# A diffusion block on eight cores: convolution taps over three engines, an earlier mean, constant TensorE products in waits

## The chip, the cores and the metric

The kernel runs on all 8 NeuronCores of one Trainium2 chip (two dies, cores 0 to 3 and 4 to 7). Each core computes 128 of the 1024 tokens. The metric is the device time of the slowest core in microseconds, median of several runs.

## The reference, cut to what matters

Two layers work on x (1024 tokens, 1024 channels): layer 0 is differential attention, layer 1 a Conformer convolution module. The change lies in the end of layer 0 (its layer norm) and in layer 1.

```python
def conformer_conv_mixer(h, w_in, dw_w, dw_b, ln_g, ln_b, w_out):
    a, g, z = jnp.split(h @ w_in, 3, axis=-1)
    y = a * jax.nn.sigmoid(g)
    y = depthwise_conv_centered(y, dw_w, dw_b)          # 31 taps per channel
    y = jax.nn.silu(layer_norm(y, ln_g, ln_b))
    return (y * jax.nn.silu(z)) @ w_out
...
        h = x * (1 + scale[:, None, :]) + shift[:, None, :]
...
            out = seq_mixer(kind, j, h)
...
        x = layer_norm(DEEPNORM_ALPHA * x + gate[:, None, :] * out, ln_g[i], ln_b[i])
```

## The kernel before

Channels lie on the 128 partitions, in KT = 8 tiles of 128 channels; tokens lie along the free axis. A core holds OWN = 128 tokens, and WIN = 158 with PAD = 15 neighbours on either side for the convolution. All is float32, so a matmul is two passes in the trace. The order of work on each engine is written out by hand, in `attention` and then `conformer`; each engine's list runs in order, and semaphores link them. Line numbers here are those of the kernel before.

`conformer` goes through these stages:

- Output product of the attention, residual (L1479), and layer norm 1. The mean over channels, which lie on partitions, is a matmul with the constant matrix mean_w (`average`, L1152). To shorten the end of a norm, the mean of the first four tiles (a "half" mean) is taken early and its double subtracted from the data (`off_pivot`, L1452). Then `variance` (L1461 to L1466, VectorE), a square root (ScalarE), a reciprocal (VectorE), `centre_pair` (L1469, VectorE, two tiles each), `centre_half` (L1402, GpSimd, tiles 4 to 7) and `spread` (L1474, scaling, VectorE).
- ScalarE makes h1 (L1310), TensorE the input products of layer 1 (`step`, L1149): for each tile t the value and the gate ("ag", two weight units of 8 matmuls of 158 columns), and z (8 matmuls of 128 columns). The list ORDER sets their order. "half" in it is the mean over convolution tiles 0 to 3.
- For each tile: `sigmoid(t)` on ScalarE (L1323), `mask(t)` on GpSimd (L1410, zeroes what lies outside the sequence), `glu(t)` on VectorE, which makes y (L1541), then the 31 tap products into prod: 15 by one VectorE instruction (L1555) and 16 by ScalarE, one instruction a tap (L1340, L1343). VectorE sums them (L1568). y, sig and prod have two buffers each. From tile 4 on a 32nd term, -2 times the half mean, lies in SLOT (L1353). GATES tells after which tap of which tile ScalarE takes the sigmoid of a z tile (L1316), SIGMOID_AFTER where it takes the next tile's sigmoid. GpSimd also makes x1 (L1419), the scaled residual for the end, eight instructions behind mask 0.
- Layer norm 2 over the convolution, with means and squares on TensorE (`deviation`, `square`, L1152), SiLU on ScalarE (L1366), the product with z on VectorE (L1590, even tiles) and GpSimd (L1427, odd tiles), the output product (L1149 from 503.88 us), residual (L1606), layer norm 3, final scaling on three engines, and eight stores.

SyncE issues the weight units (512 KB each) into a ring of ten, each as soon as TensorE has used the unit ten places before it.

## Time and profile before

| | |
|---|---|
| median of 3 runs | 528.63 us (528.03 to 530.26) |
| profiled execution | 533.58 us, span of its slowest core (core 2) 531.8 us; the others 519.8 to 531.5 |
| busy share of core 2's span | TensorE 89%, VectorE 66%, ScalarE 48%, GpSimd 28% |
| attention and its output product | to about 429 us |
| layer norm 1 | 429 to 434 us |
| convolution stage | 434 to 498 us |
| layer norm 2 | 498 to 504 us |
| output product, layer norm 3, end | 504 to 532 us |

Times of rows are microseconds from the start of the span on core 2. In a timeline a row gives start, length, engine, line, operation, output and inputs, shapes, and in brackets the engine's idle time before it and who ended it. Rows of equal instructions in succession are merged (xcount), and their length runs from the first start to the last end. "PEclk" is the TensorE clock that was granted, as a share of 2.4 GHz.

### The profile page before, as it was taken

To read this page: it belongs to the slowest core of one execution; us is meant where nothing else is said; L and a number is where in the kernel's file an instruction comes from. 1 tells how busy PE (TensorE), PEld (TensorE's weight loads), DVE (VectorE), ACT (ScalarE), POOL (GpSimd) and SP (SyncE) were. 2 spreads that over 40 slices of the span, in tenths; PEclk is the share of its full clock that TensorE was granted. 3 is DMA by queue.
4 is the path that set the end of the run, shared out by engine and by line. 5 is a ranking of instruction groups with operands and counts; after the bars stand their busy time and mean duration, and the time that the engine had idled before them with its cause. 6 is when DMAs were issued, how large, how long until landed. Compare 5 with 4: busy or idle time off the path is not lost.

```text
span 531.8 us, 7922 instructions; the slowest of 8 cores (519.8 to 531.8 us)
## 1 busy us (share of the span) xinstructions
PE 475.7 (89%) x3140; PEld 441.1 (83%) x3140; DVE 349.4 (66%) x452; ACT 257.8 (48%) x475; POOL 149.9 (28%) x108
## 2 busy tenths in 40 slices
PE   2388999998799999999999999999999969996293
PEld 2388989988789988988978988988989969996292
DVE  0336447368686657887876877874862545999944
ACT  2555653324643443463453463453465147888522
POOL 1666454005053201432402433402203124001113
PEclk9996778888688889999999999999999989999587
DMA  6897782035345112218313217111118977884001
GB/s 207 285 295 225 237 288 82 25 98 156 118 143 173 41 52 108 88 36 247 108 39 120 71 50 247 71 39 41 41 41 238 315 259 223 252 244 154 0 2 39
DMA packets 21205, 73.09 MB, mean 137 GB/s; under 512 B 2736, under 2 KB 4144, under 8 KB 21040
## 3 DMA queue, kind: packets, MB, share of 16 engines
q1 hardware_dynamic: 21168, 72.58, 43.1%
q8 instruction: 25, 0.41, 0.3%
q14 instruction: 12, 0.10, 0.1%
HBM read 72.05 MB, written 0.52 MB: 136 GB/s over the span
## 4 chain that ended last, share of the span: by engine, by line
PE 67%; DVE 11%; issue 7%; POOL 6%; DMA 4%; ACT 4%; SPq 0%; POOLq 0%; DVEq 0%; ACTq 0%
PE keep_ps L306 20%; PE keep_ps L297 16%; PE keep_ps L1149 13%; PE keep_ps L336 6%; PE keep_ps L314 4%; PE keep_ps L368 3%; DMA at_unit<-in_w_shift 3%; POOL at_straight L777 2%; PE keep_ps L357 2%; DVE cf_conv L1568 2%; DMA at_unit<-in_w_scale 2%; DVE at_prob L846 1%; POOL at_turned L777 1%; POOL at_prob L756 1%; DVE at_weight L840 1%
## 5 line engine op out<-in xcount | busy, mean ns | idle before, releaser
L306 PE MATMUL keep_ps<-at_wv_hi,at_h_hi 128*128 128x256 f32 x320 | 94.2, 294 | 0.0
L306 PE MATMUL keep_ps<-at_wv_lo,at_h_hi 128*128 128x256 f32 x320 | 93.0, 290 | 0.0
L306 PE MATMUL keep_ps<-at_wv_hi,at_h_lo 128*128 128x256 f32 x320 | 92.8, 290 | 0.0
L831 DVE TENSOR_REDUCE at_peak<-keep_ps 79x1 f32<-79x1280 f32 x32 | 47.5, 1486 | 48.3 <-PE keep_ps L336 48.3
L627 ACT ACTIVATE at_prob<-keep_ps,at_peak 79x1280 f32<-79x1280 f32 x28 | 37.2, 1327 | 82.9 <-DVE at_peak L831 46.3
L756 POOL TENSOR_SCALAR at_prob<-at_prob,at_weight 79x1280 f32<-79x1280 f32 x16 | 21.3, 1333 | 173.5 <-DVE at_weight L840 173.1
L306 PEld LDWEIGHTS keep_ps<-at_wv_hi,at_h_lo 128*128 128x128 f32 x320 | 64.9, 203 | 0.0
L306 PEld LDWEIGHTS keep_ps<-at_wv_hi,at_h_hi 128*128 128x128 f32 x320 | 64.2, 201 | 0.7
L306 PEld LDWEIGHTS keep_ps<-at_wv_lo,at_h_hi 128*128 128x128 f32 x320 | 64.2, 201 | 0.0
L1149 PE MATMUL keep_ps<-cf_h,cf_unit 128*128 128x158 f32 (+1 forms) x384 | 50.8, 296 | 4.1 <-ACT cf_h L1310 4.1
L297 PE MATMUL keep_ps<-at_h_hi,at_wk_hi 128*128 128x512 f32 (+1 forms) x192 | 52.8, 387 | 1.8 <-DVE at_h_lo L819 1.8
L1149 PEld LDWEIGHTS keep_ps<-cf_h,cf_unit 128*128 128x128 f32 x384 | 50.5, 195 | 4.3 <-issue 4.3
L297 PE MATMUL keep_ps<-at_h_lo,at_wk_hi 128*128 128x512 f32 (+1 forms) x192 | 51.7, 381 | 0.0
L297 PE MATMUL keep_ps<-at_h_hi,at_wk_lo 128*128 128x512 f32 (+1 forms) x192 | 51.2, 378 | 0.0
L814 DVE SCALAR_TENSOR_TENSOR at_straight<-at_unit,at_row_c 128x1024 f32<-128x1024 f32 x32 | 39.8, 1244 | 4.1 <-DMA at_unit<-in_mod_t 3.7
L314 PE MATMUL keep_ps<-at_h_win,at_unit 128*128 128x158 f32 x256 | 40.5, 318 | 1.8 <-ACT keep_og L661 1.8
L436 PE MATMUL keep_ps<-at_c_cols,at_unit 128*128 128x2 f32 x128 | 22.2, 304 | 20.5 <-DMA at_unit<-in_w_scale 20.5
L314 PEld LDWEIGHTS keep_ps<-at_h_win,at_unit 128*128 128x128 f32 x256 | 38.6, 206 | 2.1 <-ACT keep_og L661 2.0
L297 PEld LDWEIGHTS keep_ps<-at_h_lo,at_wk_hi 128*128 128x128 f32 x192 | 34.9, 208 | 6.0
L297 PEld LDWEIGHTS keep_ps<-at_h_hi,at_wk_hi 128*128 128x128 f32 x192 | 34.7, 207 | 6.2 <-issue 2.1
L297 PEld LDWEIGHTS keep_ps<-at_h_hi,at_wk_lo 128*128 128x128 f32 x192 | 34.8, 207 | 6.0
L1343 ACT ACTIVATE cf_prod<-cf_y,cf_taps 128x128 f32<-128x128 f32 x120 | 39.7, 492 | 0.0
(189 smaller groups left out, 901.5 us busy)
## 6 DMA issues: line engine op xcount, KB each, us to landing
cf_unit<-in_w_f SPq DMA_DIRECT2D x40, 512.0 KB, 6.5
at_unit<-in_mod_t SPq DMA_DIRECT2D x32, 512.0 KB, 6.0
at_unit<-in_w_f SPq DMA_DIRECT2D x16, 512.0 KB, 3.8
st_xs<-in_x_t SPq DMA_DIRECT2D x8, 640.0 KB, 8.2
at_unit<-in_w_scale SPq DMA_DIRECT2D x8, 512.0 KB, 6.9
at_unit<-in_w_shift SPq DMA_DIRECT2D x8, 512.0 KB, 6.6
at_kv_raw<-in_w_k SPq DMA_DIRECT2D x8, 512.0 KB, 6.1
at_kv_raw<-in_w_v SPq DMA_DIRECT2D x8, 512.0 KB, 5.3
```

The source lines that it names most:

```text
L297: last = nc.tensor.matmul(ps[:, bank, 0:n], wt[:, w], h[:, kt, at:at + n], start=(kt == 0 and part == 0), stop=(kt == KT - 1 and part == 2))
L306: last = nc.tensor.matmul(out, h[:, kt, tok], w[:, kt // 4, cols], start=(kt == 0 and part == 0), stop=(kt == KT - 1 and part == 2))
L314: last = nc.tensor.matmul(out, unit_tile(u)[:, kt * P:(kt + 1) * P], src[:, kt, :], start=kt == 0, stop=kt == KT - 1)
L336: last = nc.tensor.matmul(ps[0:QROWS, bank, 0:n], q[:, mp, rows], k_s[:, mp, at:at + n], start=first, stop=not first)
L368: last = nc.tensor.matmul(ps[:, 7, 0:WIN], v[:, v_slot(g // 2, key), cols], a_t[:, tg % 2, k * WIN:(k + 1) * WIN], start=key == 0, stop=ke ...
L436: last = nc.tensor.matmul(scale_psum(kt), unit_tile(("first", kt, 1))[:, n * P:(n + 1) * P], c_cols[:, n, :], start=n == 0, stop=n == KT - 1)
L627: nc.scalar.activation(prob[0:QROWS, buf, :], ps[0:QROWS, 0:3, :].rearrange("p b n -> p (b n)")[:, 0:LT], ACT.Exp, bias=peak[0:QROWS, s:s ...
L756: nc.gpsimd.tensor_scalar(prob[0:QROWS, 1 + i, :], prob[0:QROWS, 1 + i, :], weight[0:QROWS, i:i + 1], 1.0, ALU.mult, ALU.mult).then_inc(sc ...
L814: nc.vector.scalar_tensor_tensor(out=straight[:], in0=unit_tile(("mod", n)), scalar=1.0, in1=row_c, op0=ALU.mult, op1=ALU.mult, accum_out= ...
L831: nc.vector.tensor_reduce(peak[0:QROWS, s:s + 1], ps[0:QROWS, bank:bank + 3, :].rearrange("p b n -> p (b n)")[:, 0:LT], AX.X, ALU.max, neg ...
L1149: return nc.tensor.matmul(to, weights(u, kt), src[:, kt, :], start=kt == 0, stop=kt == KT - 1)
L1343: nc.scalar.activation(term, window, ACT.Copy, scale=taps[:, t, k:k + 1]).then_inc(prod_done, 1)
```

## The change

- Taps are divided in three: VectorE 0 to 7, GpSimd 8 to 17 (one instruction for ten taps), ScalarE 18 to 30. The VectorE and GpSimd products are written by one helper, `tap_product`. The reduction and y wait for the new semaphore pool_done as well.
- GpSimd's list: behind mask 0 comes, for each tile, the tap product, the next mask and, for tiles 0 to 3, two of the eight x1 instructions.
- ScalarE's places for sigmoids move to lower tap numbers (SIGMOID_AFTER, GATES).
- In ORDER the half mean moves from behind the products of tile 6 to ahead of them.
- TensorE gets constant products (`keep_warm`, mean_w by mean_w into a bank that is free): 14 behind the last square of layer norm 1, 8 and 14 ahead of the squares and means of the last convolution tiles, 14 behind the last square of layer norm 2. Nobody reads what they make.
- `centre_half` waits for the square root where it waited for the mean and the squares, in all three norms.

```diff
-    TAPS_ACT = 16
-    TAPS_DVE = CONF_KW - TAPS_ACT
+    TAPS_DVE, TAPS_POOL = 8, 10
+    FIRST_ACT = TAPS_DVE + TAPS_POOL
+    TAPS_ACT = CONF_KW - FIRST_ACT
-    SIGMOID_AFTER = 10
+    SIGMOID_AFTER = 8
...
-    for t in range(3):
+    for t in range(2):
         ORDER += [("z", t), ("ag", 4 + t)]
-    ORDER += [("half", 0), ("z", 3), ("ag", KT - 1)] + [("z", t) for t in range(4, KT)]
+    ORDER += [("z", 2), ("half", 0), ("ag", KT - 2), ("z", 3), ("ag", KT - 1)] + [("z", t) for t in range(4, KT)]
...
-    GATES = {3: {8: 0}, 5: {8: 1}, 6: {1: 2, 5: 3, 8: 4}, 7: {2: 5, 6: 6, 10: 7}}
+    GATES = {3: {6: 0}, 5: {6: 1}, 6: {1: 2, 4: 3, 7: 4}, 7: {2: 5, 5: 6, 8: 7}}
...
+    WARM_NORM, WARM_CONV = 14, (0, 8, 14)
...
+        def tap_product(engine, t, first, taps_n):
+
+            row = y[:, t % 2, first:first + OWN]
+            windows = bass.AP(row.tensor, row.offset, [row.ap[0], [1, OWN], [1, taps_n]])
+            return engine.tensor_mul(prod[:, t % 2, :, first:first + taps_n], windows,
+                                     taps[:, t, first:first + taps_n].unsqueeze(1).broadcast_to([P, OWN, taps_n]))
...
+        def keep_warm(times, bank):
+
+            for _ in range(times):
+                nc.tensor.matmul(ps[:, bank, 0:P], mean_w[:], mean_w[:], start=True, stop=True)
...
         average(ps[:, 6, 0:WIN], sq[:, KT - 1, :], False, True).then_inc(var_ready, 1)
+        keep_warm(WARM_NORM, 7)
...
-        for kt in range(HALF + 1, KT - 1):
+        for kt, times in zip(range(HALF + 1, KT - 1), WARM_CONV):
+            keep_warm(times, 6)
             square(kt - 1)
             deviation(kt)
+        keep_warm(WARM_CONV[-1], 6)
         square(KT - 2)
         deviation(KT - 1).then_inc(cshift_ready, 1)
         square(KT - 1).then_inc(cvar_ready, 1)
+        keep_warm(WARM_NORM, 6)
...
-        def centre_half(x, by, n, shifted, squared, done):
-
-            pool.wait_ge(shifted, 1)
-            pool.wait_ge(squared, 5)
+        def centre_half(x, by, n, root, done):
+
+            pool.wait_ge(root, 1)
...
-        for kt in range(KT):
-            nc.gpsimd.tensor_scalar(x1[:, kt, :], res[:, kt, CENTRE], cols[:, AGAIN, kt:kt + 1],
-                                    cols[:, ABIAS, kt:kt + 1], ALU.mult, ALU.add).then_inc(x1_done, 1)
-        for t in range(1, KT):
-            mask(t)
-        centre_half(conv, own_shift, OWN, cshift_done, csq_done, ccentred_pool)
+        for t in range(KT):
+            pool.wait_ge(glu_done, t + 1)
+            if t >= 2:
+
+                pool.wait_ge(conv_done, t - 1)
+            tap_product(nc.gpsimd, t, TAPS_DVE, TAPS_POOL).then_inc(pool_done, 1)
+            if t + 1 < KT:
+                mask(t + 1)
+            if t < HALF:
+                for kt in (2 * t, 2 * t + 1):
+                    nc.gpsimd.tensor_scalar(x1[:, kt, :], res[:, kt, CENTRE], cols[:, AGAIN, kt:kt + 1],
+                                            cols[:, ABIAS, kt:kt + 1], ALU.mult, ALU.add).then_inc(x1_done, 1)
+        centre_half(conv, own_shift, OWN, cstd_done, ccentred_pool)
...
             dve.wait_ge(prod_done, (ct + 1) * TAPS_ACT)
+            dve.wait_ge(pool_done, ct + 1)
```

TensorE's order, in the kernel before, from z tile 2 to the squares of the first tiles (cf_h is h1, cf_unit the weights, cf_conv the convolution, cf_csq its squares):

```order
L1149 MATMUL keep_ps<-cf_h,cf_unit 128x128 x8
L1149 MATMUL keep_ps<-cf_h,cf_unit 128x158 x16
L1152 MATMUL keep_ps<-cf_conv,cf_mean_w 128x128 x4
L1149 MATMUL keep_ps<-cf_h,cf_unit 128x128 x8
L1149 MATMUL keep_ps<-cf_h,cf_unit 128x158 x16
L1149 MATMUL keep_ps<-cf_h,cf_unit 128x128 x32
L1152 MATMUL keep_ps<-cf_conv,cf_mean_w 128x128
L1152 MATMUL keep_ps<-cf_csq,cf_mean_w 128x128 x5
```

The same stretch in the changed kernel, and one group further:

```order
L1158 MATMUL keep_ps<-cf_h,cf_unit 128x128 x8
L1161 MATMUL keep_ps<-cf_conv,cf_mean_w 128x128 x4
L1158 MATMUL keep_ps<-cf_h,cf_unit 128x158 x16
L1158 MATMUL keep_ps<-cf_h,cf_unit 128x128 x8
L1158 MATMUL keep_ps<-cf_h,cf_unit 128x158 x16
L1158 MATMUL keep_ps<-cf_h,cf_unit 128x128 x32
L1161 MATMUL keep_ps<-cf_conv,cf_mean_w 128x128
L1161 MATMUL keep_ps<-cf_csq,cf_mean_w 128x128 x5
L1161 MATMUL keep_ps<-cf_conv,cf_mean_w 128x128
L1166 MATMUL keep_ps<-cf_mean_w 128x128 x8
L1161 MATMUL keep_ps<-cf_csq,cf_mean_w 128x128
L1161 MATMUL keep_ps<-cf_conv,cf_mean_w 128x128
```

The four mean products moved from behind the 16 matmuls of tile 6 to ahead of them, so tile 6, z tile 3, tile 7 and z tiles 4 to 7 stand behind them now. The constant products (L1166) are new among the last means and squares; two more groups of 14 follow.

GpSimd's order in the convolution stage before (cf_sig is masked, cf_x is x1):

```order
L1410 TENSOR_TENSOR cf_sig<-cf_sig,cf_edge 128x2x15
L1419 TENSOR_SCALAR cf_x<-keep_work,cf_cols 128x128 x8
L1410 TENSOR_TENSOR cf_sig<-cf_sig,cf_edge 128x2x15 x7
L1402 TENSOR_TENSOR cf_conv<-cf_conv,cf_shift 128x512
L1427 TENSOR_TENSOR cf_conv<-cf_conv,cf_z_s 128x128 x4
```

and the first two tiles of it in the changed kernel:

```order
L1427 TENSOR_TENSOR cf_sig<-cf_sig,cf_edge 128x2x15
L1116 TENSOR_TENSOR cf_prod<-cf_y,cf_taps 128x128x10
L1427 TENSOR_TENSOR cf_sig<-cf_sig,cf_edge 128x2x15
L1445 TENSOR_SCALAR cf_x<-keep_work,cf_cols 128x128 x2
L1116 TENSOR_TENSOR cf_prod<-cf_y,cf_taps 128x128x10
L1427 TENSOR_TENSOR cf_sig<-cf_sig,cf_edge 128x2x15
L1445 TENSOR_SCALAR cf_x<-keep_work,cf_cols 128x128 x2
```

A product of ten taps now stands ahead of every mask from the second on, and the x1 instructions come in pairs behind four of the masks.

## Rows read from the trace of the kernel before

**Rows 1.** Page, its first line and the chain that ended last, by engine:

```profile
span 531.8 us, 7922 instructions; the slowest of 8 cores (519.8 to 531.8 us)
...
PE 67%; DVE 11%; issue 7%; POOL 6%; DMA 4%; ACT 4%; SPq 0%; POOLq 0%; DVEq 0%; ACTq 0%
```

**Rows 2.** Timeline of VectorE (DVE) in the convolution stage:

```profile
441.06 0.32 DVE L1541 TENSOR_TENSOR cf_y<-keep_ps,cf_sig 128x158 f32<-128x158 f32 x1 [5.84 <-POOL cf_sig L1410]
441.42 2.16 DVE L1555 TENSOR_TENSOR cf_prod<-cf_y,cf_taps 128x1920 f32<-128x1920 f32 x1
446.63 0.32 DVE L1541 TENSOR_TENSOR cf_y<-keep_ps,cf_sig 128x158 f32<-128x158 f32 x1 [3.05 <-POOL cf_sig L1410]
...
453.36 4.28 DVE L1568 TENSOR_REDUCE cf_conv<-cf_prod 128x128 f32<-128x3968 f32 x1
...
484.60 2.15 DVE L1555 TENSOR_TENSOR cf_prod<-cf_y,cf_taps 128x1920 f32<-128x1920 f32 x1
486.88 0.32 DVE L1541 TENSOR_TENSOR cf_y<-keep_ps,cf_sig 128x158 f32<-128x158 f32 x1
...
493.68 4.42 DVE L1568 TENSOR_REDUCE cf_conv<-cf_prod 128x128 f32<-128x4096 f32 x1
```

**Rows 3.** Timeline of ScalarE (ACT), first sigmoid and tile 1:

```profile
440.28 0.30 ACT L1323 ACTIVATE cf_sig<-keep_ps 128x158 f32<-128x158 f32 x1 [3.25 <-PE keep_ps L1149]
...
447.41 3.13 ACT L1343 ACTIVATE cf_prod<-cf_y,cf_taps 128x128 f32<-128x128 f32 x10
450.33 0.33 ACT L1323 ACTIVATE cf_sig<-keep_ps 128x158 f32<-128x158 f32 x1
```

**Rows 4.** Timeline of TensorE (PE), 420 to 522 us:

```profile
420.82 7.70 PE L1149 MATMUL keep_ps<-keep_og,cf_unit 128*128 128x158 f32 x56
...
434.04 37.43 PE L1149 MATMUL keep_ps<-cf_h,cf_unit 128*128 128x158 f32 x272 [4.13 <-ACT cf_h L1310]
471.30 1.05 PE L1152 MATMUL keep_ps<-cf_conv,cf_mean_w 128*128 128x128 f32 x8
...
514.92 6.42 PE L1149 MATMUL keep_ps<-cf_conv,cf_unit 128*128 128x128 f32 x56
```

**Rows 5.** Windows: busy us (instructions) by engine, granted clock, DMA share, GB/s:

```profile
429.90:434.00 4.10, 0.00 (x1) 0.00 (x0) 3.96 (x8) 2.54 (x5) 1.54 (x1) 1.00 1.00 408
434.20:437.60 3.40, 3.40 (x14) 3.40 (x14) 1.02 (x3) 2.67 (x7) 0.00 (x0) 0.50 0.21 81
...
503.80:509.20 5.40, 5.32 (x25) 5.35 (x26) 2.29 (x7) 3.87 (x8) 1.86 (x4) 0.50 0.00 0
```

**Rows 6.** Groups by line and form, GpSimd: xcount | busy us, mean ns:

```profile
L745 POOL TENSOR_TENSOR at_wk_lo<-at_kv_raw,at_wk_hi 128x1024 fp32r<-128x1024 f32 x8 | 20.4, 2551 | 2.2 <-ACT at_wk_hi L549 2.2
```

**Rows 7.** Timelines of VectorE and GpSimd in and after the norms:

```profile
430.53 1.34 DVE L1469 TENSOR_TENSOR keep_work<-keep_work,cf_shift 128x316 f32<-128x316 f32 x1
...
433.43 0.48 DVE L1469 TENSOR_TENSOR keep_work<-keep_work,cf_shift 128x316 f32<-128x316 f32 x1
...
498.99 0.29 DVE L1461 COPY cf_shift<-keep_ps 128x128 f32<-128x128 f32 x1 [0.56 <-PE keep_ps L1152]
...
502.24 0.49 DVE L1474 TENSOR_TENSOR cf_conv<-cf_conv,cf_rstd 128x128 f32<-128x128 f32 x2
...
510.14 0.61 DVE L1606 SCALAR_TENSOR_TENSOR cf_last_row<-keep_ps,keep_mod,cf_x 128x128 f32<-128x128 f32 x2 [3.95 <-PE keep_ps L1149]
...
499.36 1.37 POOL L1402 TENSOR_TENSOR cf_conv<-cf_conv,cf_shift 128x512 f32<-128x512 f32 x1 [12.51 <-DVE cf_shift L1461]
...
506.26 0.45 POOL L1427 TENSOR_TENSOR cf_conv<-cf_conv,cf_z_s 128x128 f32<-128x128 f32 x1 [0.22 <-ACT cf_conv L1366]
```

**Rows 8.** Timeline of GpSimd in the convolution stage:

```profile
440.96 2.86 POOL L1419 TENSOR_SCALAR cf_x<-keep_work,cf_cols 128x128 f32<-128x128 f32 x2
...
450.74 0.25 POOL L1410 TENSOR_TENSOR cf_sig<-cf_sig,cf_edge 128x30 f32<-128x30 f32 x1 [4.14 <-ACT cf_sig L1323]
...
484.78 2.07 POOL L1410 TENSOR_TENSOR cf_sig<-cf_sig,cf_edge 128x30 f32<-128x30 f32 x1 [7.63 <-ACT cf_sig L1323]
```

## What the change does to the time

> **What bounds the kernel now.** I read the page first: the span of core 2, the slowest core, and the chain of waits, in which TensorE holds two thirds and VectorE comes second [rows 1]. The change touches nothing before the last sum of squares of the first layer norm (about 429.9 us), so all of it is decided in the last 102 us. I then went through the timelines of the five engines from there.
>
> The convolution is bound by VectorE. For each of eight tiles it makes y (L1541), multiplies 15 taps (L1555, 2.15 us) and reduces 31 or 32 terms (L1568, 4.28 or 4.42 us) [rows 2]. From the y of tile 1 (446.63) to that of tile 7 (486.88) are 40.25 us for six rounds, nearly all of it VectorE's own work. ScalarE's ten taps take 2.92 us from first start to next instruction (447.41 to 450.33, 0.293 each) [rows 3], so its 16 taps and a sigmoid come to some 5.2 us of a 6.5 us round: it waits. GpSimd is almost idle. TensorE starts the input products at 434.04 and works without a gap to the squares, yet needs only 0.269 us a matmul of 158 columns (56 passes, two a matmul, in 7.70 us less the last one's tail of 0.16) and 0.224 of 128 columns (56 passes in 6.42 less 0.16) [rows 4]; its results lie ready, save at the start.
>
> Around it TensorE bounds. After the 4.1 us without matmuls in layer norm 1 the granted clock falls from 1.00 to 0.50 (1.2 GHz) for 3.4 us, and 7 matmuls go through where 12 or 13 would; after the long waits for the last convolution tiles the clock is 0.50 still in 503.80 to 509.20, where 25 passes take 5.40 us, 0.43 us a matmul instead of 0.224 [rows 5].
>
> **Part 1, taps 8, 10, 13.** VectorE: the 15-tap product is 1920 elements in 2.15 us. At that row's slope (some 2.07 us to the next start, 1.04 ns an element plus 0.07) 8 taps step in 1.14 us: 0.93 less a round. Six rounds after the y of tile 1 give 5.6 us, the last tile's product 0.9 more. ScalarE: three taps fewer, 0.88 us; at some 4.3 us a tile it stays behind VectorE's new 5.6.
>
> GpSimd's ten taps are an instruction form the trace lacks: 1280 elements, two inputs, runs of ten. Nearest in size is its product of 128x1024, 2551 ns [rows 6]; with the 512-wide one of 1.37 us [rows 7] the slope is 2.3 ns an element, so 3.15 us. The upper bound comes from the mask of 2 rows of 15: 0.25 us [rows 8] against 0.15 fixed plus 0.07 for its elements leaves up to 0.026 us for a row, 3.3 us for 128 rows, so 6.5 us. I take 3.15, since those bigger instructions also have rows of 128 to 1024 with no visible step at a row. The Trainium skill, "GPSIMD Engine Reference", section 3, advises VectorE for elementwise work, two-input GpSimd work being about 2.6 cycles an element at 1.2 GHz; by that page 1280 elements would be an estimated 2.8 us plus dispatch, and the sum here would be the same, since it hides.
>
> What hides it: VectorE does y(t+1), then the 4.2 us reduction of tile t; GpSimd starts on y(t+1) at once (0.09 us after it), ends about 3.6 us after that y began and adds the mask by 3.8. The two may overlap, since the mask at 450.74 took 0.25 us in the middle of a reduction. But GpSimd and a VectorE product of two SBUF operands exclude each other: of two x1 instructions at 440.96 (2.86 us for the pair, a VectorE product of 2.16 inside it, so 0.35 to 0.45 each by themselves) the second stood still until the product of 441.42 had ended, and the mask at 484.78 took 2.07 us beside the product of 484.60 [rows 2, 8]. The Trainium skill, "SBUF — State Buffer", section "Who interferes with whom", has the same rule, with tensor_reduce free of it; the rows agree on both.
>
> So three losses and a gain. In tiles 1 to 3 the two x1 instructions behind each GpSimd product and mask reach into VectorE's next product, which starts 4.43 us after y: one running instruction at most, 0.3 each, 0.9 in all. The stall of 0.2 at tile 7's mask goes. At the start VectorE's product (first at the lock, 0.04 against 0.09 us after y) and then GpSimd's 3.15 stand in a row before mask 1: y(1) comes 4.95 us after y(0), against 5.57 (441.06 to 446.63), where eight x1 stood before that mask: 0.6 gained.
>
> **Part 2, mean of four tiles before tile 6.** With faster rounds the reduction of tile 3 ends near 466.2 (it began y(4) + 0.24). TensorE, one tile pair earlier at the mean, gets there near 465.1 and waits 1.1 us; ready at 466.6, ScalarE's two -2 mean writes are done by 467.3, just before reduction 4 wants them (467.5). At its old place, after tile 6 (L1152 at 471.30 [rows 4]), the mean would come near 469.9 and VectorE would stand 2.7 us. Queued behind the waiting TensorE are tile 6, z 3, tile 7 and z 4 to 7: their ends become 470.9, 472.7, 477.0, 478.8 and so on to 484.2. ScalarE's fourth gate now stands at tap 7 of tile 6 and is reached at 476.9, so it waits until 478.9, and behind it are sigmoid 7, mask 7 and y(7): y(7) 0.8 late, and reduction 6 another 0.6 late for tile 6's last taps. This is TensorE becoming the bound for a moment; 1.4 us.
>
> **Part 3, constant products.** Norm 1: 14 x 0.224 = 3.1 us, 429.9 to 433.0, in a gap to 434.04; nothing queues behind them. What is left of the gap is 1 us, and I take the clock as kept: the first 16 matmuls go in 4.3 us instead of 6.05 (434.04 to 440.1, sigmoid at 440.28 [rows 3]), 1.75 gained. Convolution: TensorE's products end at 484.2, mean and squares so far at 486.1, then 8 products (1.8), a square and a mean, 14 products (3.1) to about 491.5, while the last reduction ends near 491.1. Behind them wait square 6 and the mean over tile 7: the mean is ready some 1.25 us after the reduction, against 0.88 now (498.11 to 498.99 [rows 2, 7]): 0.4 lost, although at full clock. Then 14 more to 495.5; the first output product is wanted about 496.8. Output products: from the first scaling of conv to the first residual are now 7.9 us (502.24 to 510.14), but GpSimd's last gated tile begins 4.0 us after that scaling (506.26) and ends at 4.45 [rows 7]; two matmuls at full clock and the hand-over end at 5.05. 2.85 gained.
>
> **Part 4, centre_half waits for the root.** GpSimd's subtraction of four tiles starts when the mean is there and locks VectorE's centre_pair out: 1.34 us at 430.53 against 0.48 at 433.43 [rows 7]. Moved behind the square root, it runs beside the reciprocal (one input, no lock) and reaches into the first scaling. Reciprocal plus scaling come earlier by 0.15 in norm 1 (subtraction 1.54), 0.4 in norm 2 (1.37) and 0.1 in the last norm; its result is wanted only by the fourth scaling.
>
> **Sum** for core 2: -0.15 (norm 1) -1.75 (first products) -0.6 (y 1) -5.6 (rounds) -0.2 +0.9 (lock) +0.8 (gate wait) -0.9 (last product) +0.6 (late taps) +0.4 (queued means) -0.4 (norm 2) -2.85 (output) -0.1 = -9.85. The profiled execution took 533.6 with a span of 531.8; it was 5 us over the median of 528.63, but the stretches I use run at a granted 1.00 or 0.50 here, and no other, so I subtract from the median: 528.6 - 9.9 = **518.7 us**.
>
> **Rivals.**
> A, small rows are dear on GpSimd in part: at 4.4 us a product (1.0 us for 128 rows) VectorE's product waits for the lock, a round is the product + 1.75 = 6.15 us instead of 5.6 and some of my losses vanish in it: about 521.5. For: the mask row leaves room. Against: it is no more than 0.01 to 0.03 us.
> B, the clock falls although the products run: the waits left are about 1 us each, but clock and activity are seen here only with waits of 4 us. Losing 1.75 and 2.85: 523.3.
> C, slower: GpSimd's product becomes the round. From product P, y(1) to y(7) is 6(P + 1.75) against 40.25, y(1) itself moves by P - 5.6, and later gains of 3.6 and 0.3 remain: 7P - 39.3. It turns slower from P = 5.6 and at the bound of 6.5 costs 6.6 us: 535.2. The place is the wait of L1555 and L1568 on GpSimd.
> D, the split does nothing because TensorE bounds the stage: its 16 + 8 units need 16 x 2.155 + 8 x 1.79 = 48.8 us and the waits named above, to 484.2, against 491.1 for the last reduction. It would have to run a fifth slower, for instance at a granted clock of 0.8 also here; then its units end near 495, nothing is gained in the rounds, and 526 to 528 stays.
>
> **How the numbers follow.** My forecast 0.70 (515.5 to 521); A 0.10; B 0.10; D 0.04; C 0.06. The range reaches over forecast, A and B: 515.5 to 524.5, with 0.12 outside for C, D and some better case. A measurement of this kernel can tell about 0.5% from no change, so below 526.0 counts as faster: forecast, A, B and part of D, 0.91; within 0.5% 0.03; slower 0.06.
>
> **What would show it.** Right: GpSimd's tap product near 3.15 us, VectorE's near 1.2, y to y 5.6 us in the early rounds; granted clock 1.00 from norm 1 to the end of the output products; first residual 5 us after the first scaling; a wait of ScalarE on z in tile 6. Wrong: a GpSimd product over 4 us, VectorE's product stretched beside it, a 0.50 stretch in either norm, or constant products of 0.43 us that delay the means.

## The result, and the profile after

| | before | after |
|---|---|---|
| median | 528.74 us (528.03 to 530.26, 4 runs) | 512.29 us (510.97 to 530.41, 4 runs) |
| ratio | | 0.969, 95% interval 0.964 to 0.973 |
| profiled execution | 533.58 us, span 531.8 | 511.75 us, span 509.9 |

The gain is 16.4 us where 9.9 were forecast; 512.3 lies 3.2 us under the range. The after run of 530.41 had two pairs of cores at a lower granted clock and is in the median but not in the ratio.

The page of the changed kernel, its first line and its chain by engine. TensorE's share fell, VectorE's rose [rows 1]:

```profile
span 509.9 us, 8113 instructions; the slowest of 8 cores (503.8 to 509.9 us)
...
PE 64%; DVE 14%; issue 7%; POOL 5%; DMA 5%; ACT 4%; SPq 0%; POOLq 0%; ACTq 0%; DVEq 0%
```

Windows of its core 6 (busy us and instructions of PE, PEld, DVE, ACT, POOL, then granted clock, DMA share, GB/s):

```profile
418.90:422.60 3.70, 3.24 (x29) 3.05 (x28) 3.40 (x9) 2.50 (x5) 1.41 (x1) 1.00 0.67 267
423.00:426.60 3.60, 3.60 (x29) 3.60 (x28) 0.87 (x3) 2.56 (x6) 0.00 (x0) 1.00 0.00 0
427.00:478.00 51.00, 51.00 (x413) 51.00 (x412) 44.79 (x25) 40.06 (x128) 30.56 (x24) 1.00 0.70 227
484.40:488.50 4.10, 4.10 (x33) 3.81 (x34) 2.20 (x7) 3.77 (x8) 1.77 (x4) 1.00 0.01 4
```

The gap of norm 1 holds the constant products, and the granted clock is 1.00 in every stretch where [rows 5] had 0.50.

TensorE's timeline on the same core, from the constant products of norm 1 to the output products:

```profile
418.86 3.29 PE L1166 MATMUL keep_ps<-cf_mean_w 128*128 128x128 f32 x28
422.68 31.45 PE L1158 MATMUL keep_ps<-cf_h,cf_unit 128*128 128x158 f32 x240 [0.54 <-ACT cf_h L1328]
...
476.21 3.29 PE L1166 MATMUL keep_ps<-cf_mean_w 128*128 128x128 f32 x28
479.34 0.39 PE L1161 MATMUL keep_ps<-cf_csq,cf_mean_w 128*128 128x128 f32 x2
...
484.38 8.72 PE L1158 MATMUL keep_ps<-cf_conv,cf_unit 128*128 128x128 f32 x72 [0.79 <-DVE cf_conv L1609]
```

Behind them 14 more constant products follow. The 36 output matmuls take 8.72 us where the same 72 passes took 10.85 us in the kernel before:

```profile
503.88 10.85 PE L1149 MATMUL keep_ps<-cf_conv,cf_unit 128*128 128x128 f32 x72 [4.50 <-DVE cf_conv L1590]
```

The 14 products at 476.21 end about as the last reduction does (479.59, below), so they hardly hold up the last means.

VectorE's timeline: y (L1566), its tap product (L1116), the reduction (L1587), mean (L1485), scaling (L1498), first residual (L1625); it answers to [rows 2, 7]:

```profile
418.69 0.33 DVE L1485 COPY cf_shift<-keep_ps 128x158 f32<-128x158 f32 x1 [0.63 <-PE keep_ps L1161]
...
421.46 0.69 DVE L1498 TENSOR_TENSOR keep_work<-keep_work,cf_rstd 128x158 f32<-128x158 f32 x2
...
428.04 0.32 DVE L1566 TENSOR_TENSOR cf_y<-keep_ps,cf_sig 128x158 f32<-128x158 f32 x1 [4.17 <-POOL cf_sig L1427]
428.40 1.23 DVE L1116 TENSOR_TENSOR cf_prod<-cf_y,cf_taps 128x1024 f32<-128x1024 f32 x1
432.59 0.32 DVE L1566 TENSOR_TENSOR cf_y<-keep_ps,cf_sig 128x158 f32<-128x158 f32 x1 [2.97 <-POOL cf_sig L1427]
...
444.19 0.31 DVE L1566 TENSOR_TENSOR cf_y<-keep_ps,cf_sig 128x158 f32<-128x158 f32 x1
...
449.74 0.31 DVE L1566 TENSOR_TENSOR cf_y<-keep_ps,cf_sig 128x158 f32<-128x158 f32 x1
...
468.41 0.32 DVE L1566 TENSOR_TENSOR cf_y<-keep_ps,cf_sig 128x158 f32<-128x158 f32 x1 [0.86 <-POOL cf_sig L1427]
469.53 4.42 DVE L1587 TENSOR_REDUCE cf_conv<-cf_prod 128x128 f32<-128x4096 f32 x1 [0.80 <-ACT cf_prod L1361]
...
475.17 4.42 DVE L1587 TENSOR_REDUCE cf_conv<-cf_prod 128x128 f32<-128x4096 f32 x1
...
480.17 0.29 DVE L1485 COPY cf_shift<-keep_ps 128x128 f32<-128x128 f32 x1 [0.25 <-PE keep_ps L1161]
...
482.67 0.57 DVE L1498 TENSOR_TENSOR cf_conv<-cf_conv,cf_rstd 128x128 f32<-128x128 f32 x2
...
488.52 0.61 DVE L1625 SCALAR_TENSOR_TENSOR cf_last_row<-keep_ps,keep_mod,cf_x 128x128 f32<-128x128 f32 x2 [1.82 <-PE keep_ps L1158]
```

A round is 5.55 us (444.19 to 449.74). The two idle times at tiles 6 and 7 (0.86 before y 7, 0.80 before reduction 6) are the ones forecast. GpSimd's timeline, its subtraction in norm 1 (L1419, `centre_half`) and two of its eight tap products:

```profile
420.33 1.41 POOL L1419 TENSOR_TENSOR keep_work<-keep_work,cf_shift 128x632 f32<-128x632 f32 x1 [3.46 <-ACT cf_rstd L1323]
...
428.54 3.83 POOL L1116 TENSOR_TENSOR cf_prod<-cf_y,cf_taps 128x1280 f32<-128x1280 f32 x1 [0.58 <-DVE cf_y L1566]
...
438.98 2.89 POOL L1116 TENSOR_TENSOR cf_prod<-cf_y,cf_taps 128x1280 f32<-128x1280 f32 x1 [1.53 <-DVE cf_y L1566]
```

ScalarE's timeline, z tile 4 and sigmoid 7 behind VectorE's idle time, then the table load and the first SiLU group:

```profile
467.25 0.28 ACT L1334 ACTIVATE cf_z_s<-keep_ps 128x128 f32<-128x128 f32 x1 [2.03 <-PE keep_ps L1158]
...
467.73 0.33 ACT L1341 ACTIVATE cf_sig<-keep_ps 128x158 f32<-128x158 f32 x1
...
481.56 1.28 ACT L1313 ACT_TABLE_LOAD   x1
...
483.07 3.62 ACT L1384 ACTIVATE cf_conv<-cf_conv,keep_vec 128x128 f32<-128x128 f32 x8
```

The product takes 2.88 to 2.89 us in the later rounds; the first one, released while VectorE's product of 428.40 still runs, shows 3.83. ScalarE stands 2.03 us for z tile 4, with sigmoid 7 behind it.

To see where the time went I take the same rows on all eight cores and the median of each stretch, from the mean of norm 1 to the end ("the last stretch"):

| stretch | before | after | gain | forecast |
|---|---|---|---|---|
| norm 1, mean to first scaling | 3.38 | 2.77 | 0.61 | 0.15 |
| first scaling to y 0 | 8.93 (7.9 to 9.5) | 6.58 | 2.35 | 1.75 |
| y 0 to y 1 | 5.57 | 4.57 | 1.00 | 0.6 |
| y 1 to y 7 | 40.24 | 35.80 | 4.44 | 4.1 |
| y 7 to end of the last reduction | 11.22 | 11.19 | 0.03 | 0.3 |
| last reduction to mean | 0.89 | 0.58 | 0.31 | -0.4 |
| norm 2, mean to first scaling | 3.25 | 2.50 | 0.75 | 0.4 |
| first scaling to first residual | 7.82 (6.7 to 8.3) | 5.85 | 1.97 | 2.85 |
| first residual to mean of norm 3 | 12.17 | 12.22 | -0.05 | 0 |
| norm 3, mean to first scaling | 2.92 | 2.40 | 0.52 | 0.1 |
| to the end | 6.57 | 6.74 | -0.17 | 0 |
| **whole last stretch** | 102.4 | 91.2 | 11.2 | 9.85 |

(Medians of parts need not add up to the median of the whole.) So 11.2 us are in these stages as the two profiles show them, and some 5 us of the 16.4 were not seen in either.

### The profile page after: what moved, and what is told of

Read it like the earlier page. It is cut to its first block, busy times and chain, and to the rows that moved or that the text cites. A ratio compares the mean times of both kernels' runs of the same rounds, so it can differ in the third digit from the quotient of the medians.

```text
span 509.9 us, 8113 instructions; the slowest of 8 cores (503.8 to 509.9 us)
## 1 busy us (share of the span) xinstructions
PE 465.4 (91%) x3240; PEld 430.9 (85%) x3240; DVE 345.0 (68%) x452; ACT 251.0 (49%) x451; POOL 170.0 (33%) x116
## 4 chain that ended last, share of the span: by engine, by line
PE 64%; DVE 14%; issue 7%; POOL 5%; DMA 5%; ACT 4%; SPq 0%; POOLq 0%; ACTq 0%; DVEq 0%
PE keep_ps L1158 16%; PE keep_ps L306 15%; PE keep_ps L297 15%; PE keep_ps L336 6%; PE keep_ps L368 4%; PE keep_ps L314 3%; DMA at_unit<-in_w_shift 3%; DVE at_prob L846 2%; PE keep_ps L357 2%; DMA at_unit<-in_mod_t 2%; DVE at_straight L814 2%; POOL at_prob L756 2%; POOL at_straight L777 1%; POOL at_turned L777 1%; PE keep_ps L1161 1%
## 5 line engine op out<-in xcount | busy, mean ns | idle before, releaser
L306 PE MATMUL keep_ps<-at_wv_hi,at_h_hi 128*128 128x256 f32 x320 | 92.1, 288 | 1.1 <-ACT at_v L580 1.1
L306 PE MATMUL keep_ps<-at_wv_lo,at_h_hi 128*128 128x256 f32 x320 | 90.8, 284 | 0.0
L306 PEld LDWEIGHTS keep_ps<-at_wv_hi,at_h_hi 128*128 128x128 f32 x320 | 61.4, 192 | 2.1 <-ACT at_v L580 1.3
L306 PEld LDWEIGHTS keep_ps<-at_wv_hi,at_h_lo 128*128 128x128 f32 x320 | 62.3, 195 | 0.0
L306 PEld LDWEIGHTS keep_ps<-at_wv_lo,at_h_hi 128*128 128x128 f32 x320 | 61.3, 192 | 0.0
L297 PE MATMUL keep_ps<-at_h_hi,at_wk_hi 128*128 128x512 f32 (+1 forms) x192 | 50.5, 372 | 6.4 <-DVE at_h_lo L819 6.4
L297 PE MATMUL keep_ps<-at_h_lo,at_wk_hi 128*128 128x512 f32 (+1 forms) x192 | 49.2, 366 | 0.0
L297 PEld LDWEIGHTS keep_ps<-at_h_hi,at_wk_hi 128*128 128x128 f32 x192 | 32.6, 193 | 10.7 <-issue 6.6
L745 POOL TENSOR_TENSOR at_wv_lo<-at_kv_raw,at_wv_hi 128x1024 fp32r<-128x1024 f32 x8 | 23.1, 2910 | 50.2 <-ACT at_wv_hi L549 50.2
L314 PEld LDWEIGHTS keep_ps<-at_h_win,at_unit 128*128 128x128 f32 x256 | 36.9, 198 | 2.8 <-ACT keep_og L661 2.0
L436 PE MATMUL keep_ps<-at_c_cols,at_unit 128*128 128x2 f32 x128 | 20.0, 287 | 18.7 <-DMA at_unit<-in_w_scale 15.3
```

What stands on the lines that cost most here:

```text
L297: last = nc.tensor.matmul(ps[:, bank, 0:n], wt[:, w], h[:, kt, at:at + n], start=(kt == 0 and part == 0), stop=(kt == KT - 1 and part == 2))
L306: last = nc.tensor.matmul(out, h[:, kt, tok], w[:, kt // 4, cols], start=(kt == 0 and part == 0), stop=(kt == KT - 1 and part == 2))
L314: last = nc.tensor.matmul(out, unit_tile(u)[:, kt * P:(kt + 1) * P], src[:, kt, :], start=kt == 0, stop=kt == KT - 1)
L436: last = nc.tensor.matmul(scale_psum(kt), unit_tile(("first", kt, 1))[:, n * P:(n + 1) * P], c_cols[:, n, :], start=n == 0, stop=n == KT - 1)
L745: nc.gpsimd.tensor_sub(lo, kv_raw[:, n % 2, :], hi.bitcast(F32)).then_inc(kv_lo, 1)
```

## The experiments

Two questions: what each part gives, and where the other 5 us are. "Last stretch" is again the median of eight cores from the profile. The runs were made on four chips: e1 to e4, e5 to e8, e9 to e15 and e16 to e18 share one each. e6, e7, e10 and e11 are one profiled execution each.

**e1, the kernel before, unchanged.**

> The kernel before, unchanged. From the first mean of layer norm 1 to the end the traces give 102.4 us before (median of 8 cores) and 91.2 after, so 11.2 of the 16.4 us gained lie in the changed stretch; 5.2 lie before it, in attention code that the change does not touch. Theory 1: these 5 us are the state of the chip: in the profiled execution of before four cores had a granted clock of 0.81 from 60 to 200 us. Then executions of this kernel differ among themselves by that much, a profiled one without a 0.81 stretch ends near 525 us, and its last stretch is again 102.4 us. Theory 2: the change does shorten the attention part; then this kernel stays at 528 to 529 us even where no core shows 0.81.

Measured: 524.22 us (ratio 0.999, interval 0.997 to 1.002, against 525.6), last stretch 102.5, no core at 0.81 after 140 us. So the kernel before is 4 to 5 us faster here than in the first comparison. Where those 5 us go was not shown by it; my place for them, the attention part, was only argued, and e12 shows another.

**e2, no constant products.**

```diff
-    WARM_NORM, WARM_CONV = 14, (0, 8, 14)
+    WARM_NORM, WARM_CONV = 0, (0, 0, 0)
```

> The changed kernel without any constant product (all counts 0). Theory clock: the granted clock falls to 0.50 in both norms again; the first input products take 1.7 to 3 us longer, the output products 2 us, the means 0.3: 5 us slower than the changed kernel, 517 us, last stretch 96 us. Rival: GpSimd and ScalarE now bound the start (tap product 0 on GpSimd) and the norm (SiLU on ScalarE), so that the slow clock is half hidden: 2 us slower, 514 us.

Measured: ratio to before 0.988 (0.982 to 0.993), profiled execution 517.34. Last stretch 94.7: 3.5 us longer than the changed kernel's. First scaling to y 0 is 8.07 (1.5 more), last reduction to mean 0.89 (0.3), first scaling to first residual 7.49 (1.6). This lies between the two theories, 5 us and 2: a part of what the slow matmuls cost is covered.

**e3, constant products alone, on the kernel before.**

```diff
         average(ps[:, 6, 0:WIN], sq[:, KT - 1, :], False, True).then_inc(var_ready, 1)
+        keep_warm(WARM_NORM, 7)
...
-        for kt in range(HALF + 1, KT - 1):
+        for kt, times in zip(range(HALF + 1, KT - 1), WARM_CONV):
+            keep_warm(times, 6)
```

> The kernel before with the constant products alone. Theory clock: first sigmoid 4.6 us after the first input product, output products at 0.22 us a matmul; 4 to 5 us faster than before. The last reduction ends 7 us later here than in the changed kernel, so the 22 products ahead of the last means end well before it: nothing waits for them, but a wait of TensorE for the last reduction is left and the clock may fall in it: then the output products keep 0.50 and only 2 to 3 us are gained.

Measured: 520.84 us, ratio 0.992 (0.989 to 0.996). Last stretch 98.2, 4.3 less than before. The clock does dip near 481 us for some 3 us on five of the eight cores but is back before the output products, which take as long as in the changed kernel (5.78 to the first residual).

**e4, the mean of four tiles back behind tile 6's products.**

```diff
-    for t in range(2):
+    for t in range(3):
         ORDER += [("z", t), ("ag", 4 + t)]
-    ORDER += [("z", 2), ("half", 0), ("ag", KT - 2), ("z", 3), ("ag", KT - 1)] + [("z", t) for t in range(4, KT)]
+    ORDER += [("half", 0), ("z", 3), ("ag", KT - 1)] + [("z", t) for t in range(4, KT)]
```

> The changed kernel with the mean of four tiles back behind the products of tile 6. My step: the mean comes 3.3 us later and VectorE stands 2.7 us ahead of its reduction 4, but tile 7's and z 4's products come 1.1 us earlier, so that 1.4 us of waits in tiles 6 and 7 go: net 1.3 us slower, 513.6. Rival: the later reductions absorb nothing and the waits in tile 6 stay: 2.7 us slower, 515.

Measured: 517.5 us, last stretch 93.8: 2.5 us slower than the changed kernel, the rival's number. y 1 to y 7 grows by 3.4 and y 7 to the last reduction shrinks by 0.9. VectorE's timeline on core 4, reduction 4 and y 7:

```profile
462.84 4.42 DVE L1587 TENSOR_REDUCE cf_conv<-cf_prod 128x128 f32<-128x4096 f32 x1 [4.39 <-ACT cf_prod L1371]
...
474.59 0.32 DVE L1566 TENSOR_TENSOR cf_y<-keep_ps,cf_sig 128x158 f32<-128x158 f32 x1
```

VectorE stands 4.39 us for ScalarE's copy of the mean, where my step said 2.7. Behind it, y 7 and the reduction of tile 6 have no wait at all: from y 6 to y 7 are 5.69 us instead of 6.64, and the reduction comes 0.9 sooner after y 7. So both waits went, as my step had it, and the stall was priced 1.7 us too low. The rival, in which the waits stay, has the number by luck.

**e5, the changed kernel again.**

> The changed kernel, unchanged, against before in turns. Theory 1 (the extra 5 us of the first comparison were a 0.81 clock on one die in the attention part of before): before comes near 524 to 525.6 us and this one 11 to 12 us lower, ratio 0.977 to 0.979. Theory 2 (the change shortens the attention part too): ratio 0.969 again.

Measured: 513.53 us against 524.59, ratio 0.979 (0.976 to 0.981), last stretch 91.2. Where before has no low clock, the change gains 11.1 us: what the stages say. Two of the six executions of the changed kernel, 522.6 and 527.2 us, had a pair of cores at a mean clock of 0.93 and 0.91; such pairs come to it too.

**e6, centre_half as before.**

```diff
-            pool.wait_ge(root, 1)
+            pool.wait_ge(shifted, 1)
+            pool.wait_ge(squared, 5)
```

> The changed kernel with centre_half waiting for mean and squares as before. My step priced the later start at 0.15, 0.4 and 0.1 us in the three norms; the trace after shows 0.6, 0.75 and 0.5 from mean to first scaling. If the lock is all of it, these three return to 3.38, 3.25 and 2.92 us, and the last stretch is 93.0 to 93.1 us. If ScalarE's table load ahead of SiLU (1.28 us behind the root) is the bound in norm 2, the first SiLU comes only some 0.65 later.

Measured: last stretch 92.7, 1.5 us more. The three norms return to 3.38, 3.25 and 2.92 us. The lock theory holds in all three. SiLU's table load (1.28 us at 481.56 above) does bound norm 2 in the changed kernel, which is why 0.07 of it comes back in the next stretch (5.78 for 5.85). Another 0.14 comes back ahead of y 0 (6.44 for 6.58).

**e7, taps 15 and 16, the other three parts kept.**

> Taps 15 and 16 on VectorE and ScalarE and x1 in a row as before, with the other three parts of the change. The rounds go back to 40.2 us for six, y(0) to y(1) to 5.57, y(7) to the last sum to 11.2: last stretch 91.2 + 5.4 = 96.6 us. If the early mean costs something when the rounds are slow (TensorE waits for tile 3 with tile 6 behind it), y(1) to y(7) is longer than 40.24.

Measured: last stretch 97.3, 6.1 us more than the changed kernel: rounds 40.0, y 0 to y 1 5.57, y 7 to the last reduction 12.1 (11.2 expected). The traces show where the rest comes from. Two rows of core 7, TensorE's mean of four tiles and ScalarE's sigmoid of z tile 4:

```profile
459.81 0.79 PE L1153 MATMUL keep_ps<-cf_conv,cf_mean_w 128*128 128x128 f32 x2 [2.85 <-DVE cf_conv L1576]
```

```profile
475.49 0.28 ACT L1325 ACTIVATE cf_z_s<-keep_ps 128x128 f32<-128x128 f32 x1 [2.13 <-PE keep_ps L1150]
```

TensorE stands 2.85 us for the reduction of tile 3, which the long rounds bring late. On cores 0 and 6 the clock stays at 1.00 and the last stretch is 96.5 us, as expected; on the other six it falls to 0.50 behind that wait, tiles 6 and 7 come late (on core 7 y 7 then waits 0.83 us and the reduction of tile 6 another 1.03), and the last stretch is 97.1 to 98.9 us. Taking parts away costs 6.1 (taps), 3.5 (constant products), 2.5 (early mean) and 1.5 (centre_half), 13.6 together for 11.2: the early mean is worth its 2.5 only beside the short rounds.

**e8, z tile 4's sigmoid moved out of tile 6.**

```diff
-    GATES = {3: {6: 0}, 5: {6: 1}, 6: {1: 2, 4: 3, 7: 4}, 7: {2: 5, 5: 6, 8: 7}}
+    GATES = {3: {6: 0}, 5: {6: 1}, 6: {1: 2, 4: 3}, 7: {0: 4, 3: 5, 6: 6, 9: 7}}
```

> The changed kernel with the sigmoid of z tile 4 taken in tile 7 rather than tile 6 (GATES only). In the trace of the changed kernel ScalarE stands 2.2 us for z tile 4 after tap 7 of tile 6, and sigmoid 7, y 7 and tile 6's last five taps wait behind it. If TensorE bounds only through that wait, y(1) to y(7) shrinks by 0.8 us and y(7) to the last sum by 0.9: 1.7 us faster than the changed kernel. If tile 7's own products are what is late, y(7) stays and at most 0.9 is gained. If the gates now crowd tile 7, nothing is gained.

Measured: 513.39 us, ratio 0.979, last stretch 91.05: nothing. VectorE's timeline on core 3:

```profile
462.98 0.32 DVE L1566 TENSOR_TENSOR cf_y<-keep_ps,cf_sig 128x158 f32<-128x158 f32 x1
...
469.59 4.42 DVE L1587 TENSOR_REDUCE cf_conv<-cf_prod 128x128 f32<-128x4096 f32 x1 [0.84 <-ACT cf_prod L1361]
...
475.50 0.29 DVE L1485 COPY cf_shift<-keep_ps 128x128 f32<-128x128 f32 x1 [1.15 <-PE keep_ps L1161]
```

y 7 is 0.93 us earlier, as expected, and has no wait. The gain was given back twice: ScalarE's taps of tile 7 are late by 0.84, and the mean comes 1.48 us after the reduction instead of 0.58, because the 14 constant products ahead of it now end too late. This is the queue that the prediction priced at 0.4 us.

**e9, both mended.**

```diff
-    GATES = {3: {6: 0}, 5: {6: 1}, 6: {1: 2, 4: 3, 7: 4}, 7: {2: 5, 5: 6, 8: 7}}
+    GATES = {3: {6: 0}, 5: {6: 1}, 6: {1: 2, 4: 3}, 7: {0: 4, 3: 5, 7: 6, 12: 7}}
-    WARM_NORM, WARM_CONV = 14, (0, 8, 14)
+    WARM_NORM, WARM_CONV = 14, (0, 8, 5)
```

> Moving the sigmoid of z tile 4 alone brought y 7 forward by 0.93 us, but the last reduction still waited 0.9 us for ScalarE's taps of tile 7, and the mean behind it came 1.48 us late instead of 0.58: the 14 constant products ahead of it were still in TensorE's queue. Here the last z sigmoid comes behind the last tap and those 14 become 5. If these two queues are the cause: y(7) to the last sum 10.1 us, last sum to mean 0.58, last stretch 89.2 us, 2 us faster than the changed kernel. If fewer constant products let the clock fall: output products 2 us longer, and nothing is gained.

Measured: last stretch 89.35, 1.85 us less than the changed kernel. On core 5 (VectorE):

```profile
469.05 0.32 DVE L1566 TENSOR_TENSOR cf_y<-keep_ps,cf_sig 128x158 f32<-128x158 f32 x1
...
474.92 4.42 DVE L1587 TENSOR_REDUCE cf_conv<-cf_prod 128x128 f32<-128x4096 f32 x1
...
479.92 0.29 DVE L1485 COPY cf_shift<-keep_ps 128x128 f32<-128x128 f32 x1 [0.25 <-PE keep_ps L1161]
```

Both waits are gone and the clock stays at 1.00 until 502 us, behind the last matmul. 511.43 us median, ratio 0.960 (0.958 to 0.963), but against a before of 531.5: on this chip all 11 executions of before took 530 to 533 us. Three of the seven executions of e9 took 521.5, 554.2 and 565.6 us, with cores at mean clocks down to 0.91, 0.83 and 0.81; none of the three was profiled.

**e10, GpSimd with 17 taps.**

```diff
-    TAPS_DVE, TAPS_POOL = 8, 10
+    TAPS_DVE, TAPS_POOL = 4, 17
```

> The changed kernel with taps divided 4, 17, 10. GpSimd's product: 2.88 us for 1280 elements gives 4.9 us for 2176 if elements set its price, 2.9 plus little if its 128 rows do. With 4.9 the lock rule says: GpSimd ends 5.3 us after y(t), VectorE's product (0.6 us) cannot start before, the mask stands beside it, so a round takes 5.9 to 6.2 us against 5.57 though VectorE has 0.5 us less work. Without a lock a round is VectorE's work, 5.05 us, or waits only for the mask, 5.6.

Measured on core 3, VectorE's timeline:

```profile
437.16 1.54 DVE L1116 TENSOR_TENSOR cf_prod<-cf_y,cf_taps 128x512 f32<-128x512 f32 x1
438.83 0.32 DVE L1566 TENSOR_TENSOR cf_y<-keep_ps,cf_sig 128x158 f32<-128x158 f32 x1
...
444.97 0.32 DVE L1566 TENSOR_TENSOR cf_y<-keep_ps,cf_sig 128x158 f32<-128x158 f32 x1
```

and GpSimd's:

```profile
433.53 4.63 POOL L1116 TENSOR_TENSOR cf_prod<-cf_y,cf_taps 128x2176 f32<-128x2176 f32 x1
438.12 0.68 POOL L1427 TENSOR_TENSOR cf_sig<-cf_sig,cf_edge 128x30 f32<-128x30 f32 x1
```

4.63 us for 2176 elements after 2.88 for 1280 is 1.95 ns an element and 0.4 fixed: elements set the price. Both products have 128 rows, so at most the 0.4 is theirs, 0.003 us a row. VectorE's product of four taps, 0.68 us where it is free, takes 1.54 behind GpSimd's, and the mask 0.68 instead of 0.24 behind VectorE's. A round is 6.14 us. The lock holds in both directions. The last stretch is 94.1 us, 2.9 more than the changed kernel's; on cores 6 and 7 it is 98.6 and 99.9, because both go to 0.81 at about 467 us, although all constant products are there. Core 6, which was at 1.00 from 137 to 465 us:

```profile
467.00:500.00 33.00, 32.74 (x243) 32.52 (x242) 21.66 (x33) 14.76 (x37) 10.31 (x8) 0.81 0.21 68
```

**e11, constant products in the norms only.**

```diff
-    WARM_NORM, WARM_CONV = 14, (0, 8, 14)
+    WARM_NORM, WARM_CONV = 14, (0, 0, 0)
```

> The changed kernel with 14 constant products in each of the two norms, none among the last convolution tiles. Theory: TensorE's waits of some 2 and 5 us there let the clock fall to 0.50 before the last mean, so that mean comes 0.3 us later and norm 2's 14 products run at 0.43 us each, 6 us, past the first SiLU: output products start late and slowly, last stretch 93 to 94 us. Rival: norm 2's own products are enough to bring the clock back: 91.5 us.

Measured: last stretch 91.6 (91.3 to 94.2), the rival's number. The clock falls before the last means on core 0:

```profile
478.80:485.20 6.40, 4.05 (x19) 4.05 (x20) 5.75 (x11) 2.50 (x5) 1.27 (x1) 0.50 0.00 0
485.50:505.00 19.50, 17.51 (x152) 16.96 (x150) 10.37 (x29) 6.53 (x15) 5.72 (x11) 1.00 0.01 1
```

It is back with the output products, so the 22 products among the last convolution tiles are worth 0.4 us, not 2. Cores 6 and 7 are the exception: they go to 0.81 at about 488 us and take 93.1 and 94.2 us.

**e12 to e15, one job: before, after, after without and before with the constant products.** The open question is the 5 us.

> The kernel before again. If the chip of this job grants all cores 0.95, this is 524 to 525 us like the kernel it is compared with; if it is one where before runs at 0.93 and 531 us, then so does this.

> The changed kernel again. 512 to 513.5 us; ratio 0.979 on an undisturbed chip, 0.965 where before is at 531 us.

> The changed kernel without constant products. Stretch 94.7 us, so 515.5 to 517 us undisturbed. Where before is at 531: if the low clock goes with the missing constant products, this is at 522 or more in all its executions.

> The kernel before with constant products alone. Stretch 98.2 us, so 519 to 521 us undisturbed. Where before is at 531: if the low clock goes with the missing constant products, this stays at 519 to 521; if with the tap division, it is at 526.

Measured, against a before of 530.62: e12 530.78 (ratio 1.000); e13 511.98 (0.967, 0.960 to 0.974); e14 524.62 (0.989, 0.987 to 0.992); e15 522.32 (0.983, 0.971 to 0.995). It is the chip of e9. In e12's profiled execution cores 2 and 3 have mean clocks of 0.930 and 0.926 and spans of 523.9 and 528.1 us. Windows of core 3:

```profile
420.50:427.00 6.50, 4.70 (x18) 4.73 (x19) 2.92 (x7) 3.90 (x10) 0.00 (x0) 0.50 0.31 127
427.50:432.50 5.00, 5.00 (x40) 5.00 (x39) 2.38 (x2) 2.30 (x8) 2.75 (x3) 1.00 0.51 175
433.00:488.00 55.00, 52.88 (x353) 52.46 (x351) 46.39 (x22) 42.51 (x143) 5.91 (x13) 0.81 0.59 192
```

The attention part (137 to 420 us) is at 1.00. The clock falls to 0.50 in norm 1, returns, and goes to 0.81 at 433 us, on cores 2 and 3 alone, for the rest of the kernel but a stretch at 0.50. Now TensorE bounds the convolution, through the mean of four tiles:

```profile
467.76 4.42 DVE L1568 TENSOR_REDUCE cf_conv<-cf_prod 128x128 f32<-128x4096 f32 x1 [5.83 <-ACT cf_prod L1353]
```

VectorE stands 5.83 us for ScalarE's copy of that mean. Core 3's last stretch is 110.2 us, the median core's 102.2. In e13 this stretch of core 2 is at 1.00, and so are all other cores up to the last norm:

```profile
433.00:500.00 67.00, 66.21 (x546) 65.46 (x545) 56.47 (x56) 44.47 (x134) 32.51 (x33) 1.00 0.49 153
```

In e14 cores 2 to 5 have 0.81 from 432 or 433 us on. All 12 executions of before and all 4 of e14 had at least one pair of cores at a mean clock of 0.94 or less; none of e13's had. So in this job the low clock goes with the missing constant products in the changed kernel, and e14's 12.6 us over e13 are their worth here, against 3.5 in undisturbed stages. They do not keep it away for certain: in e15, where the kernel before has them, two of four executions had one pair at 0.94 to 0.95 (525 us) and two had none (518 and 520).

**e16 and e17, the 14 products of norm 1 alone added, and alone taken away; e18, the version of e9 again.**

```diff
         average(ps[:, 6, 0:WIN], sq[:, KT - 1, :], False, True).then_inc(var_ready, 1)
-        keep_warm(WARM_NORM, 7)
```

> The kernel before with 14 constant products in norm 1 and nowhere else. By itself the dip in norm 1 costs 2 to 3 us. If the 0.81 stretch follows from that dip, there is none here in the convolution stage, also on a chip where before is at 531: about 522 us, 8 to 9 below before there, against 2 to 3 below on an undisturbed chip (before 524.5). If 0.81 comes to any kernel with a light load there, this stays at 528.

> The changed kernel without the 14 products of norm 1, all others kept. Undisturbed: 1.5 to 3 us slower than the changed kernel, 514 to 515. Where before is at 531: if 0.81 follows from the dip in norm 1, it is back, the input products become the bound of the convolution stage, and the kernel is at 522 to 524.

> The changed kernel with z sigmoids moved and 5 for 14 constant products again: last stretch 89.3 us on every core, 510 to 511 us; no 0.50 and no 0.81 in it.

Measured, against a before of 530.6: e16 526.0 (0.989, 0.978 to 1.000), e17 526.04 (0.994, 0.990 to 0.997), e18 511.49 (0.965, 0.958 to 0.973). Windows of e17 on core 5:

```profile
423.70:426.90 3.20, 3.20 (x14) 3.20 (x14) 0.88 (x3) 2.58 (x6) 0.00 (x0) 0.50 0.08 29
...
434.60:519.00 84.40, 80.41 (x558) 79.85 (x556) 61.05 (x67) 46.60 (x140) 34.26 (x36) 0.81 0.38 120
```

Without these 14 products, all eight cores of the profiled execution go to 0.81 at 433 to 435 us; its last stretch is 104.8 us, longer than before's 102.4, and each of its ten executions had at least three pairs of cores at a mean clock of 0.95 or less. Against e18 on the same chip, which has these 14 products and e9's two moves (1.85 us), e17 is 14.5 us slower. So fourteen matmuls in a gap are worth most of the gain on such a chip. e16 shows that they are not the whole condition: without a 0.50 in norm 1, cores 6 and 7 of its profiled execution went to 0.81 all the same:

```profile
420.00:434.80 14.80, 13.79 (x105) 13.63 (x104) 7.45 (x12) 11.12 (x31) 6.02 (x11) 1.00 0.51 153
435.20:485.00 49.80, 47.69 (x320) 47.26 (x319) 44.71 (x21) 38.40 (x130) 3.30 (x6) 0.81 0.60 194
```

and three of its four executions had such a pair, one (521.4 us) none. The last stretch of its other six cores is 99.3 to 100.7 us, some 2 us less than before's. e18's last stretch is 89.3 to 89.6 us on all cores; it has no 0.81, and 0.50 only behind the last matmul of norm 3, as the changed kernel has. Two of its six executions (519 and 521 us) had a pair at 0.95.

## Why the prediction was wrong

**The step that failed** is the one that turns the sum into a time: "the stretches I use run at a granted 1.00 or 0.50 here, and no other, so I subtract from the median". The profiled execution of before had no 0.81 in the last 102 us, and I took it to stand for the runs of the median. The signs were there: its die without a 0.81 stretch spans at most 524.6 us (the cores view), which is 526.4 with the 1.8 outside the span, 2 us under a median that I took as undisturbed. Experiments e12 to e17 showed what stands in the step's place: on some chips the kernel before runs part of the last stretch at 0.81 on pairs of cores, which adds up to 8 us to the slowest core and puts before at 528 to 533 instead of 524. The changed kernel was at 1.00 there in all three profiled executions; by their mean clocks, one execution in the first comparison and two of six in e5 had such pairs. For before in the first comparison this is inferred, since the clocks of its counted executions are not known: 528.7 fits e12's chip (530.6), not those of e1 and e5. The one profiled execution of that comparison had its 0.81 elsewhere, on the four cores of die 0 before 200 us, so a share of the 5 us from there is not excluded. Of the 6.5 us by which the gain was missed, 5.2 are by this account this step and 1.35 are terms of the sum that were too small (11.2 us in the stages for 9.85).

**Part 3 was priced without the 0.81.** 4.6 us were forecast for the clock; 3.5 are measured in undisturbed stages (e2), so there the price was too high, and 12.6 where 0.81 comes (e14 against e13). The first stage of it was under-sized also because core 2's 0.50 lasted 3.4 us and most cores' longer: 2.35 us against 1.75.

**Part 1, right in its prices, with one loss that did not come.** Rounds at 5.55 us (5.6 forecast), GpSimd's product 2.88 (3.15), VectorE's 1.22, y 0 to y 1 4.57 (4.95). The 0.9 us for the x1 instructions did not come: the rounds from y 1 to y 4 are 5.99, 5.61 and 5.55 us, and 0.33 of the first is a wait for ScalarE's taps. Rival C's price of 6.5 a product did not come either; e10 showed that elements and not rows set it. Its working had two slips: 0.25 - 0.15 - 0.07 leaves 0.03 us for two rows, 0.015 a row, which makes a bound of 5.1 us, and 7P - 39.3 at 6.5 is 6.2, not 6.6. No run shows the 0.15. In e10 the round then bounded by GpSimd came at 6.14 us, where product + 1.75 less 0.53 for VectorE's four fewer taps gives 5.85. The waits at tiles 6 and 7 came where forecast, at 0.86 and 0.80 us for 0.8 and 0.6. The lock rule held (e10).

**Part 2, right in kind, its stall priced too low**: with the mean at its old place VectorE stands 4.39 us (e4) where 2.7 were forecast. VectorE wanted the mean 36.9 us after the mean of norm 1, 1.0 sooner than forecast, and got it 0.7 later than forecast. ScalarE's wait for z tile 4 in tile 6, the price of the early mean, came as said (2.03 us), and goes with the late mean. No term of the sum rests on the 2.7.

**Part 4, too small.** Three norms gained 0.61, 0.75 and 0.52 for 0.15, 0.4 and 0.1, of which 1.5 us reach the end (e6). I let the first scaling wait for the whole of GpSimd's subtraction behind the root; but it starts at 421.46 while that subtraction is recorded from 420.33 to 421.74, and its pair takes only 0.13 us longer (0.69 for 0.56): the reciprocal covers nearly all.

**Two smaller terms.** The mean behind the constant products was not late (+0.31 gain for 0.4 loss): TensorE reached the last square at 479.34, 0.25 before the reduction ended. e8 shows that the queue is real: 1.48 us as soon as the reduction ends 1 us earlier relative to it. The output products gave 1.97 for 2.85: from the end of GpSimd's last gated tile to the first residual there are 1.3 us, not the 0.6 that I allowed.

Rival D had the 0.81 clock, but on the wrong side: I saw it as something the changed kernel might meet. In e12 it is before that meets it.

## What to carry to other kernels

A gap of a few microseconds in TensorE's work can cost more than the slow matmuls behind it: filling the gaps with constant products was worth 3.5 us in the stages, and 12.6 us on a chip where 0.81 comes without them. Before a profile is used to price a change, its span should be held against the median: if its undisturbed cores do not add up to it, the profile misses a term. And a wait that is removed at the end of a pipeline is given back if something fixed is queued there (e8); the two were worth 1.85 us only together (e9).

## What the runs showed of the hardware that I had not expected

- A granted clock of 0.81 comes to pairs of cores (2 and 3 in e12, 6 and 7 in e10, e11 and e16, two pairs in e14, all four in e17), with the other cores at 1.00 or 0.50. In e12, e14 and e17 it comes at about 432 to 435 us of the kernel, some 6 to 12 us after the cores have returned from 0.50, and stays to the end but for stretches at 0.50; in e10 and e11 it comes at about 467 and 488 us. It did not come behind 200 us in any profiled execution of e1 to e8, nor in any of the changed kernel, whose eight cores work some 355 us at 1.00. By the mean clocks of all executions, cores at a low clock came on all four chips: in 50 of 51 executions of before on those of e9 to e18, in 7 of 37 on those of e1 to e8; where in the kernel the others had it than the profiled ones is not shown. The Trainium skill, "TensorE: Matmul & The Clock Gate", section "Seeing it yourself", describes a current limiter that takes a whole die to 13/16 of 2.4 GHz once a third core of it runs dense matmuls. The value is the one seen here, and in the profiled execution of before it was the four cores of die 0 that had it, at 0.81 from 140 to 190 us. Pairs instead of dies, and dense work on eight cores without it, differ from the page, so that here the runs decide. What sets it off stays open: a dip in norm 1 makes it likely (e14, e17), but e16 and core 6 of e10 have it without one.
- A GpSimd product of two operands costs 1.95 ns an element and 0.4 us (2.88 us for 1280, 4.63 for 2176), with rows of ten or seventeen elements, and a VectorE product of two SBUF operands shows its wait for it as its own duration (1.54 us for 0.68).
- In e11, with 14 constant products behind the last square of norm 2, the clock is at 0.50 from 478.8 to 485.2 us on core 0 and at 1.00 for the output products; in the kernel before, without them, it stays at 0.50 for 17 us (492.2 to 509.3), into the output products.
